# Moving the low-half weight loads, their waits and the output adds in a two-layer encoder's MLP

## What was changed

GpSimd issues a step's `w_low[2]` load after the stores of the step before instead of ahead of them. ScalarE negates for `w_low[2]` after product 0 of the step itself (before: after product 6 of the step before), and for `w_low[0]` of the next step after product 2 (before: product 0). TensorE waits for a `w_low` ahead of the whole product 0, 3 or 6, and no longer between its matmuls with high weights and those with low ones. VectorE adds `y_part` to the last product and scales the sum (three operations, all behind the product) where it scaled and added `y_part` ahead of the product (two operations) and then scaled and added the product (two more). One subtraction on VectorE goes ahead of a `slice_low`.

```diff
--- before.py
+++ after.py
@@ -666,10 +666,11 @@
                                            accum_op=ALU.add).then_inc(y_out[r % 2], 16)
 
                 for f in range(FAST):
-                    for i in range(3):
-                        pair_low(f, i)
+                    pair_low(f, 0)
+                    pair_low(f, 1)
                     if f and is_down(f - 1):
                         down_out(f - 1)
+                    pair_low(f, 2)
                 for m in range(8):
                     low_halves(L, C_MLP + m)
 
@@ -1143,8 +1144,10 @@
                                 act.wait_ge(raw_in[s], 16 * (L * LOADS[s] + MLP_LOADS[s] + FAST // 2 + 1))
                             act.activation(wlo[:, s, part], raw[:, s, part], ACT.Copy, scale=-1.0).then_inc(neg_done, 1)
                             act.activation(whi[:, s, part], raw[:, s, part], ACT.Copy).then_inc(hi_done, 1)
-                        if f < FAST - 1 and n in (0, 3):
-                            pair_neg(f + 1, n // 3)
+                        if f and n == 0:
+                            pair_neg(f, 2)
+                        if f < FAST - 1 and n in (2, 3):
+                            pair_neg(f + 1, n - 2)
                         if late and n == 0:
                             slice_high(f - 1, 3, 5, (u_sq, hidden_count(L, f - 1, 1, 1) + 1))
                         if late and n == 1:
@@ -1180,8 +1183,6 @@
                                 hidden_high(f, 0, 1, 2, 3)
                                 act.wait_ge(u_sq, hidden_count(L, f, 1, 1) + 1)
                                 hidden_high(f, 1, 0, 0, None)
-                        if f < FAST - 1 and n == 6:
-                            pair_neg(f + 1, 2)
 
                 def end_chunk(m):
 
@@ -1839,6 +1840,8 @@
                         if n not in OPENS:
                             pe.wait_ge(*((u_p1, V + 1), None, (u_u2, V + 1), (u_p5, V + 1), (u_c, 3 * U + 3))[n - 2])
                         pe.wait_ge(u_hi, 7 * (L * PAIRS + 4) + j + 1)
+                        if n in (0, 3, 6):
+                            pe.wait_ge(u_lo[n // 3], 16 * (U + 1))
                         out = bank[BANKS[n]][:, 0:HALF_T]
                         added = n not in OPENS
 
@@ -1864,9 +1867,7 @@
                         elif newest:
                             pe.wait_ge(u_hh, made + (1, 3, 4, 5, 6, 6, 7)[n])
                         mm(out, high(end), src(0, end), start=False, stop=False, skip_group_check=added)
-                        if n in (0, 3, 6):
-                            pe.wait_ge(u_lo[n // 3], 16 * (U + 1))
-                        else:
+                        if n not in (0, 3, 6):
                             pe.wait_ge(u_dlo, L * LOWS + 28 + 4 * f + (1, 2, None, 3, 4)[n - 1])
                         for k in range(blocks_k):
                             mm(out, low(k), src(0, k), start=False, stop=False, skip_group_check=added)
@@ -1995,21 +1996,15 @@
                     tt(acc[:, 0:T], acc[:, 0:T], sq[:, 0:T], ALU.add).then_inc(acc_step, 1)
                 dve.wait_ge(acc_step, n + 2)
 
-            def add_sums(L, m):
-
-                dve.wait_ge(x_in[m], 16 + 32 * (L + 1))
-                link(tt(y_part[m][:, :], y_part[m][:, :], rbc[:, :], ALU.mult))
-                link(tt(X[:, m, :], X[:, m, :], y_part[m][:, :], ALU.add))
-
             def residual(c, t, tp, m, scaled_in=None, dst=None, gain=None, ready=None, n_hi=None, n_sq=None, square_first=False):
 
-                if scaled_in is not None:
-                    add_sums(scaled_in, m)
                 dve.wait_ge(chunk_used, c + 1)
                 dve.wait_ge(psum_free, t + 2)
                 out = PS[tp][:, AT:AT + T]
                 if scaled_in is not None:
-                    link(tt(scaled_out[:, :], out, rbc[:, :], ALU.mult))
+                    dve.wait_ge(x_in[m], 16 + 32 * (scaled_in + 1))
+                    link(tt(scaled_out[:, :], out, y_part[m][:, :], ALU.add))
+                    link(tt(scaled_out[:, :], scaled_out[:, :], rbc[:, :], ALU.mult))
                     out = scaled_out[:, :]
                 tt(X[:, m, :], X[:, m, :], out, ALU.add).then_inc(psum_free, 1)
                 if dst is None:
@@ -2700,8 +2695,8 @@
                             tt(raw_[1], h_buf[2], raw_[0], ALU.subtract).then_inc(u_h, 1)
                         if is_up(f) and n == 6:
                             dve.wait_ge(u_h, made + 4)
+                            tt(raw_[2], raw_[5], raw_[1], ALU.subtract).then_inc(u_h, 1)
                             slice_low(f, 0, 1)
-                            tt(raw_[2], raw_[5], raw_[1], ALU.subtract).then_inc(u_h, 1)
                             tt(raw_[4], raw_[5], h_buf[2], ALU.subtract).then_inc(u_h, 1)
                             slice_low(f, 1, 3)
                         if f and is_up(f - 1):
@@ -2745,12 +2740,12 @@
                 def end_add(i):
 
                     m, (a, b) = PARTS[i]
-                    if i < KT:
-                        add_sums(DEPTH - 1, m)
                     dve.wait_ge(chunk_used, LAST_DOWN + i + 1)
                     if i:
                         dve.wait_ge(psum_free, END_X + i)
-                    link(tt(scaled_out[:, a:b], end_bank(i), rbc[:, a:b], ALU.mult))
+                    dve.wait_ge(x_in[m], 16 + 32 * DEPTH)
+                    link(tt(scaled_out[:, a:b], end_bank(i), y_part[m][:, a:b], ALU.add))
+                    link(tt(scaled_out[:, a:b], scaled_out[:, a:b], rbc[:, a:b], ALU.mult))
                     tt(X[:, m, a:b], X[:, m, a:b], scaled_out[:, a:b], ALU.add).then_inc(psum_free, 1)
 
                 def end_squares(i):
```

## What the kernel has to compute

```python
def trunk(x, mem, p):
    for i in range(DEPTH):
        x = x + hybrid_mixer(rmsnorm(x, p["norm_mix"][i]), p, i).astype(x.dtype)
        x = x + memory_cross_attention(rmsnorm(x, p["norm_xattn"][i]), rmsnorm(mem, p["norm_mem"][i]),
                                       p["w_q"][i], p["w_kv"][i], p["w_o"][i]).astype(x.dtype)
        hdn = rmsnorm(x, p["norm_mlp"][i]) @ p["w_up"][i]
        x = x + (jnp.square(jax.nn.relu(hdn)) @ p["w_down"][i]).astype(x.dtype)
    return rmsnorm(x, p["norm_final"])
```

## The kernel as it stood

| | |
|---|---|
| time, median of 3 | 2319.49 us (2316.44 to 2324.39) |
| profiled execution: its time, its span | 2324.39 us, 2322.5 us |
| busy PE, DVE, ACT, POOL | 98%, 69%, 55%, 19% of the span |
| mean granted TensorE clock | 0.993 |
| chain that ended last | PE 82%, DMA 7% (`w_low<-wstream` 6%), DVE 6% |
| `w_low` loads | 96 of 256 KB, 4.7 us to landing; 96 of 192 KB, 3.9 us (medians) |
| `down_sum` stores | 48 of 384 KB, 6.6 us to landing (median) |

### One profiled run, no edit

One profiled execution on the slowest core, in us unless ns is written; L12 is line 12 of the kernel. 1 busy time (PEld: TensorE's weight loads), 2 busy tenths in 40 slices (PEclk: granted clock), 3 DMA queues, 4 the chain that ended last, 5 costly groups with the idle time before them and its releaser, 6 DMA issues.

```text
span 2322.5 us, 33654 instructions
## 1 busy us (share of the span) xinstructions
PE 2269.8 (98%) x12336; PEld 2114.4 (91%) x12336; DVE 1611.4 (69%) x2665; ACT 1275.4 (55%) x2616; POOL 443.3 (19%) x512
## 2 busy tenths in 40 slices
PE   8999999999999999999999999999999999999898
PEld 7999679898999999999989995998979999989897
DVE  7988774465587856756678878736656977667566
ACT  5554435555565656656446545445455656656562
POOL 1121002200113222231211110023002122231320
PEclk9999999999999999999999999999999999999999
DMA  5554327842466586687655553288215576775974
GB/s 159 117 110 104 91 87 170 183 106 55 90 169 175 126 180 132 139 184 220 125 120 110 106 126 91 69 178 183 79 46 129 150 189 129 151 168 119 221 198 109
DMA packets 128705, 313.10 MB, mean 135 GB/s; under 512 B 14678, under 2 KB 28246, under 8 KB 128548
## 3 DMA queue, kind: packets, MB, share of 16 engines
q0 software_dynamic: 72128, 135.30, 34.4%
q1 hardware_dynamic: 55844, 175.19, 23.7%
q10 hardware_dynamic: 576, 0.52, 0.1%
HBM read 276.36 MB, written 34.60 MB: 134 GB/s over the span
## 4 chain that ended last, share of the span: by engine, by line
PE 82%; DMA 7%; DVE 6%; ACT 2%; issue 2%; POOL 1%; SPq 0%; DVEq 0%; POOLq 0%; ACTq 0%
PE G L1342 28%; PE G L1861 6%; DMA w_low<-wstream 6%; PE M L1861 6%; PE G L1872 4%; PE M L1872 4%; PE G L1909 3%; PE M L1307 2%; PE M L1305 2%; PE M L1306 2%; PE M L1342 1%; DVE tap L2084 1%; PE M L1571 1%; PE G L1785 1%; PE G L1877 1%
## 5 line engine op out<-in xcount | busy, mean ns | idle before, releaser
L635 POOL DMA_DIRECT2D wlo<-wstream x236 | 209.2, 887 | 1061.4 <-ACT wlo L687 889.7
L648 POOL DMA_DIRECT2D w_low<-wstream x192 | 180.8, 945 | 661.6 <-ACT w_low L1059 661.4
L687 ACT ACTIVATE wlo<-raw 128x512 fp32r<-128x512 f32 x220 | 138.2, 628 | 304.9 <-PE G L1342 229.0
L1342 PE MATMUL G<-A_hi,whi 128*128 128x384 f32 x864 | 294.2, 340 | 9.2 <-DVE A_lo L2044 8.8
L1342 PE MATMUL G<-A_hi,wlo 128*128 128x384 f32 x864 | 290.3, 336 | 0.0
L1342 PE MATMUL G<-A_lo,whi 128*128 128x384 f32 x864 | 285.4, 336 | 0.0
L1070 ACT ACTIVATE whi<-raw 128x384 fp32r<-128x384 f32 (+1 forms) x224 | 128.8, 575 | 120.7 <-DVE raw L2613 77.6
L1070 ACT ACTIVATE whi<-raw_b 128x384 fp32r<-128x384 f32 (+1 forms) x224 | 128.8, 575 | 111.5 <-DVE raw_b L2613 71.8
L1342 PEld LDWEIGHTS G<-A_hi,whi 128*128 128x128 f32 x864 | 163.3, 189 | 13.2 <-issue 11.1
L1342 PEld LDWEIGHTS G<-A_lo,whi 128*128 128x128 f32 x864 | 162.9, 189 | 1.0
L1342 PEld LDWEIGHTS G<-A_hi,wlo 128*128 128x128 f32 x864 | 163.1, 189 | 0.0
(11 more groups left out here) (555 smaller groups left out, 6180.7 us busy)
## 6 DMA issues: line engine op xcount, KB each, us to landing
raw<-wstream SPq DMA_DIRECT2D x172, 512.0 KB, 4.2
wlo<-wstream POOLq DMA_DIRECT2D x236, 256.0 KB, 5.3
w_low<-wstream POOLq DMA_DIRECT2D x96, 256.0 KB, 4.7
w_low<-wstream POOLq DMA_DIRECT2D x96, 192.0 KB, 3.9
down_sum<-staged POOLq DMA_DIRECT2D x48, 384.0 KB, 6.6
raw_b<-wstream SPq DMA_DIRECT2D x32, 512.0 KB, 6.5
raw_b<-wstream SPq DMA_DIRECT2D x32, 384.0 KB, 4.3
raw<-wstream SPq DMA_DIRECT2D x32, 384.0 KB, 4.3
```

What stands on the lines that cost most here:

```text
L635: pool.dma_start(low, wstream[stream(L, c)][:, part], accum_op=ALU.add).then_inc(lo_in[c % 2][h], 16)
L648: pool.dma_start(w_low[i][:, 0:n], wstream[w + 2 * f + row][:, col * n:(col + 1) * n], accum_op=ALU.add).then_inc(u_lo[i], 16)
L687: act.activation(wlo[:, s, part], raw[:, s, part], ACT.Copy, scale=-1.0).then_inc(neg_done, 1)
L1342: last = mm(out, w, p[:, k, a:b], start=(k == 0 and w is w_hi and p is parts[0]), stop=(k == KT - 1 and (w is w_lo and only is None or onl ...
```

## A guess before measuring

TensorE was taken to bound the multilayer perceptron steps, with one large wait on the weight stream, for `w_low` loads (30.2 us). Terms 10 + 3 + 1 - 1 = 13 us slower gave 2332 us, range 2300 to 2346.

## Measured

The kernel now needs 1.7% more time.

The kernel took 2360.58 us (median of 4 runs, 2358.19 to 2362.62) against 2319.72 us before: ratio 1.0174, 95% interval 1.0152 to 1.0196, so 40.9 us slower. The two traces differ by 35.9 us (spans 2358.4 and 2322.5), because the profiled execution of before was itself some 5 us above the median of before. Nearly all of it lies in the MLP steps: from their first matmul to their last they take 436.1 and 437.2 us in the two layers before, 452.6 and 454.8 us after, 34.1 us more. The stretch between the layers' MLP steps grew by 2.0 us, and the one behind the last step is 78.2 us in both.

A forecast was written before the change was run, and what follows sets the result against it.

The forecast's parts named there:

- 10 of its 13 us: In the down steps: new stalls of 40 us against 30.2 us of old waits, 10 of the 13 us slowdown.
- Stalls move to product 6, behind the stores: 18 of 2.2 us: Down steps: `w_low[2]` lands late for product 6, three stalls per accumulating chunk instead of two, 40 us against 30.2.
- one event before the change: End of a down pair: step ends near 804.1 us, `w_low[0]` queues behind two stores, releases the matmul at 818.06.
- `w_low[0]` loses its reserve: 3 us over the down steps: Down steps: `w_low[0]`, requested four products (6.3 us) ahead instead of six, loses its reserve; 3 us allowed.
- The moved wait stands ahead of the whole product: TensorE at product 6 of a down step: the wait now precedes the whole product, which begins at 813.5; no separate price.
- The 30.2 us of old waits go: MLP steps: if stores delay the load 2 us less, product 6 never waits; about 2292 us; chance of faster 0.25.
- The output adds cost 1 us, the subtractions return 1 us: VectorE: one more dependent operation in the output adds, about 1 us in all; reordered subtractions return perhaps 1 us.

## Looking back

### Why the prediction had the direction right and the size wrong

The main cause of the measured 41 us is that two parts of the change act on the same load. The low half of a step's first weights (`w_low[0]`) is requested two products later, so it lands after the step should have begun, and TensorE's wait for it was moved ahead of the matmuls that used to hide such a delay. With the request alone put back the kernel took 2311.62 us, 49 us less; with the place of the wait alone put back 2317.17 us, 43 us less. The kernel before with just these two parts took 2362.51 us, against 2360.58 us for the whole change. The clock does not make the loss: in the profiled executions TensorE lost 8.7 us to its lower clock (1.2 GHz) in the MLP steps after and 10.7 us before. But with either part put back it lost none, so some 9 of the 49 and 43 us are the clock's.

That the forecast had the sign right was in the main luck: 10 of its 13 us were to come from the load behind the stores. With the request alone put back, this load still stands there and the kernel is 0.3% faster than before.

- **Stalls move to product 6, behind the stores: 18 of 2.2 us.** This was the main term of the sum, 40 us less the 30.2 us of old waits, and it failed. The trace after holds two such gaps, 2.6 us in all, and ten with 9.3 us come when the request of `w_low[0]` is put back: the stall exists, at a quarter of the size. The prediction took from one event before the change that whatever load stands behind the two accumulating stores lands 14 us after the step began. That load's flight of 10.6 us had more beside it than the stores: in its window queue 0 moved 1.33 MB and queue 1, the raw weight loads, 0.78 MB. The `w_low[2]` load that now stands behind the stores is requested 3.5 us into a down step, in one event (842.82 to 846.49 us) ahead of the next raw loads; that flight took 3.7 us, with 0.44 and 0.15 MB moved, and the median of all 24 such loads is 3.9 us.

The DMA queues in the window of that flight before the change (807.39 to 818.02 us); packets, MB, share of the 16 engines:

```profile
q0 software_dynamic: 682, 1.33, 79.5%
q1 hardware_dynamic: 285, 0.78, 22.8%
```

- **`w_low[0]` loses its reserve: 3 us over the down steps.** The mechanism was named, but its term was mis-sized by a factor of twenty: the gaps ahead of product 0 are 64.7 us, 49 of them behind down steps. A down step leaves 6.3 us between the end of product 2 and the next step; the request needs ScalarE's two copies and its negation, GpSimd's issue and the flight, 8.1 us in one such event (844.3 to 852.4 us). In the profile before the 192 KB loads landed after 3.9 us in the median, but 41 of the 96 had under 0.1 MB of queue 1 in their window (3.7 us); after, 14 had. Requested after product 2, the load of the event follows raw loads that go out at that time, and in the kernel after the medians are 5.1 us (192 KB) and 5.8 us (256 KB). That the raw loads stretch the flights is read from these windows; no run moved them alone.

On this the Trainium skill, "DMA: Bandwidth & Descriptors", section "Issuing engines are not separate DMA queues", says that DMAs from the scalar, sync and GpSimd engines run on the same 16 DMA engines and interleave. The trace agrees: while a 256 KB load of GpSimd's queue flew (846.05 to 852.41 us after), that queue's packets took 52.0% of the 16 engines' time and those of SyncE's queue 45.4%.

- **The moved wait stands ahead of the whole product.** It was read as an earlier deadline for product 6 and given no price at product 0. Between the start of a product and its first matmul with low weights stand five matmuls in a down step and seven in an up step, 0.87 and 1.22 us at their pace of 0.174 us. The mean gap in the kernel after was 1.4 us (63.6 us in 46 steps that waited), so this cover decides: with the wait put back between the matmuls 25.0 us of waits stay, without this cover 55.9.
- **The 30.2 us of old waits go.** They do, but little is gained: with `w_low[0]` no longer behind the stores and its request early, 10.2 us of waits on `w_low` stay, the stalls at product 6 among them, other waits come in, and the kernel is 0.3% faster than before (0.9952 to 0.9989). The MLP steps of its trace are 15 us shorter than before's, 10.7 of them the lower clock that before had.
- **The output adds cost 1 us, the subtractions return 1 us.** Neither was run alone. The traces show next to nothing: behind the last MLP step both take 78.2 us, and the stretch between the layers grew by 2.0 us.

In the kernel before, the late request alone cost 11 us and the moved wait alone 24 us; together they cost 45 us. In the order of loads that the change brings, either of them without the other leaves the kernel no slower than before (ratios 0.9992 and 0.997). Of the 11 us some 9 are lost inside product 0, where the listed waits add up to only 4 us more; of the 24 us the waits account for 12, and its profiled execution lost 16.1 us to the lower clock where before's lost 10.7.

### What to carry to other kernels

When a request is moved later, add up the whole way from its new trigger to its landing (the engines ahead of it, the issue, the flight) and set it against the work that is left until its use; take the flight from loads that fly beside what will then be in flight, not from a median. A wait in the middle of a piece of work is worth the work ahead of it at every load that is a little late, so a later request and an earlier wait must be priced together. One slow load in a trace does not show what it queued behind: read the bytes of all queues in its window first.

### What was not expected of the hardware

One 192 KB load took 3.7 us to land, issued 2.9 us behind the second of two 384 KB stores, with 0.15 MB of another queue's loads in its window (842.82 to 846.49 us after), and another of the same queue 10.6 us, issued 0.5 us behind the second of two such stores, with 0.78 MB of another queue's loads in its window (807.39 to 818.02 us before).

The granted TensorE clock fell to 0.50 (1.2 GHz) for 0 to 44 us of the MLP steps in the kernels of this case. The two with none stood idle there about as long as the kernel before with its 24 us: leaving the lower clock out, the gaps add up to 40 and 47 us against 45.
